# Mixers of the second half: order of the turns, of the gate product and of the constants' loads

### What does this kernel compute?

```python
def _mixer(h, w_in, w_out, ...):
    proj = (h @ w_in).astype(jnp.float32)
    da_q, da_k, da_v, ml_qk, ml_v, ml_o, ml_g = jnp.split(proj, SPLIT_IDX, axis=-1)
    y_da = _diff_attention(da_q, da_k, da_v, ...)      # 4 heads, ends in a norm of each head
    y_ml = _mlstm(ml_qk, ml_v, ml_o, ml_g, ...)
    return jnp.concatenate([y_da, y_ml], axis=-1) @ w_out

def _mlstm(...):                                       # chunked there, whole rows in the kernel
    ...
    h = num / jnp.maximum(jnp.abs(den), jnp.exp(-m))[..., None]
    h = _rmsnorm(h, norm_g).reshape(B, S, ML_WIDTH)    # of each of 4 heads of 128
    return jax.nn.sigmoid(o) * h
```

### What does the change do?

- VE and CS are put in another order, so that what the first stages need lies in front: 365 of 921 columns of VE and 416 of 2080 of CS. Only these are loaded at the start. The rest, and the broadcast row `final`, are issued in mla after its fifth unit. Waits for them are added where they are first used (the ones in mla, in the second experts' routing and in the entry of the second half are not shown).
- The pooling matrix loses a quarter that is never read: 1536 instead of 2048 columns.
- In the mixers the first two attention chunks are turned after `sums(0)` on TensorE, ahead of `gate_rows(1, 1)`, and their parts are made earlier on ScalarE and VectorE; ScalarE's `hi` of unit 14 moves behind the turned chunks, and its `weights(2)` ahead of `scores(3)`.
- The gate is multiplied in by two instructions of 128 x 512 (`gated`) before the norm's factors, and `close` is one instruction a block in place of four. GpSimd makes the factors of two heads at once. `sums` has one small instruction less.
- The recurrence of one block is turned into two banks, two chunks each, with a signal for each bank; the turn of block 0 moves into the middle of `out(0, 1)`.

```diff
@@ -28,22 +28,22 @@
 
 VEC = {}
 _o = 0
-for _n, _w in [("pool_norm", 8), ("kv_in", 8), ("attn", 8), ("ffn0", 8), ("ffn1", 8),
-               ("ng00", 8), ("ng02", 8), ("ng04", 8), ("ng10", 8), ("ng12", 8), ("ng14", 8),
-               ("kv_norm", 2), ("q_norm", 3), ("yg0", 8), ("yg1", 8),
+
+for _n, _w in [("pool_norm", 8), ("kv_in", 8), ("attn", 8), ("ffn0", 8), ("ffn1", 8), ("kv_norm", 2), ("q_norm", 3),
+               ("rw0", 320), ("rw1", 320),
+               ("ng00", 8), ("ng02", 8), ("ng04", 8), ("ng10", 8), ("ng12", 8), ("ng14", 8), ("yg0", 8), ("yg1", 8),
                ("cw0", 16), ("cw1", 16), ("cb0", 4), ("cb1", 4), ("gb0", 2), ("gb1", 2),
-               ("rw0", 320), ("rw1", 320),
                ("gw0", 64), ("gw1", 64)]:
     VEC[_n] = (_o, _w)
     _o += _w
-NVEC = _o
+NVEC, NVEC0 = _o, VEC["rw1"][0]
 CST = {}
 _o = 0
-for _n, _w in [("ident", 128), ("tri", 128), ("ones", 128), ("caus", 128), ("mask", 384),
-               ("cos", 256), ("sin", 256), ("iota", 32), ("sel", 512), ("swap", 128)]:
+for _n, _w in [("ident", 128), ("tri", 128), ("ones", 128), ("iota", 32), ("swap", 128), ("cos", 256), ("sin", 256),
+               ("mask", 384), ("caus", 128), ("sel", 512)]:
     CST[_n] = (_o, _w)
     _o += _w
-NCST = _o
+NCST, NCST0 = _o, CST["swap"][0]
 ROWS = {}
 _o = 0
 for _n, _w in [("pool_b", 1024), ("pool_scale", 1024), ("final", 1024), ("r0", 40), ("r1", 40),
...
@@ -439,8 +440,8 @@
             xsrc = W["x"].rearrange("(b p) n -> p b n", p=128)
             for b in range(2):
                 sp.dma_start(X[:, b, :], xsrc[:, b, :]).then_inc(s_x_in[b], 16)
-            sp.dma_start(VE[:, :], W["vec"]).then_inc(s_ve, 16)
-            sp.dma_start(CS[:, :], W["cst"]).then_inc(s_cs, 16)
+            sp.dma_start(VE[:, 0:NVEC0], W["vec"][:, 0:NVEC0]).then_inc(s_ve, 16)
+            sp.dma_start(CS[:, 0:NCST0], W["cst"][:, 0:NCST0]).then_inc(s_cs, 16)
             for k, stage in enumerate(STAGES):
                 for i, name in enumerate(slabs_in(stage)):
                     s = RINGS[name][0]
@@ -448,9 +449,17 @@
                         sp.wait_ge(s_unit, UNIT["ffn00"])
                     if i >= EARLY or STAGES[k - 1][:3] != "moe":
                         load_slab(sp, name)
+                    if stage == "mla" and i == 4:
+
+                        sp.wait_ge(s_ve, 16)
+                        sp.wait_ge(s_cs, 16)
+                        sp.wait_ge(s_first, 64)
+                        sp.dma_start(CS[:, NCST0:NCST], W["cst"][:, NCST0:NCST]).then_inc(s_cs, 16)
+                        sp.dma_start(VE[:, NVEC0:NVEC], W["vec"][:, NVEC0:NVEC]).then_inc(s_ve, 16)
+                        sp.dma_start(RB[:, 2, :], row_of("final")).then_inc(s_first, 16)
                 if stage == "pool":
                     for n, dst in (("pool_b", RB[:, 0, :]), ("pool_scale", RB[:, 1, :]), ("r0", RR[:, 0:40]),
-                                   ("r1", RR[:, 40:80]), ("final", RB[:, 2, :])):
+                                   ("r1", RR[:, 40:80])):
                         sp.dma_start(dst, row_of(n)).then_inc(s_first, 16)
                 if stage[:3] == "moe":
                     l = int(stage[3])
@@ -521,9 +530,9 @@
                     for z in range(2):
                         inverse_rms(mx.RSD[:, 4 * z:4 * z + 4], mx.SSD[:, 4 * z:4 * z + 4], 128, (s_ysq, 8 * l + 4 * z + 4),
                                     1.0 - lam_init(l), s_yrs)
-                    for h in range(4):
-                        inverse_rms(mx.RSM[:, 2 * h:2 * h + 2], mx.SSM[:, 2 * h:2 * h + 2], 128,
-                                    (s_nsq, 8 * l + 2 * h + 2), 1.0, s_nrs)
+                    for z in range(2):
+                        inverse_rms(mx.RSM[:, 4 * z:4 * z + 4], mx.SSM[:, 4 * z:4 * z + 4], 128,
+                                    (s_nsq, 8 * l + 4 * z + 4), 1.0, s_nrs)
                 for b in range(2):
                     inverse_rms_of_halves(SM[:, 6 + b:7 + b], (SM[:, 4 + b:5 + b], SM[:, 26 + b:27 + b]),
                                           post_place(stage)[2] ** -2.0, (s_psq, 4 * j + 2 * b + 2), s_prs)
@@ -548,7 +557,9 @@
             return t
 
         def pe_pool(pe):
-            M = slab("pm")[:, 0:2048].rearrange("p (b g t) -> p b g t", b=2, g=4)
+
+            M0 = slab("pm")[:, 0:1024].rearrange("p (g t) -> p g t", g=4)
+            M1 = slab("pm")[:, 1024:1536].rearrange("p (g t) -> p g t", g=4)
             PW = slab("pool_w")[:, 0:2048].rearrange("p (a d) -> p a d", a=8)
 
             def out(g):
...
@@ -1253,11 +1266,13 @@
 
             def turn_recurrence(b):
 
-                pe.wait_ge(s_ymn, 8 * l + 4 * b + 4)
-                pe.wait_ge(s_mem, 4 * l + 4)
+                pe.wait_ge(s_ymn, 2 * l + b + 1)
+                pe.wait_ge(*((s_ym, 4 * l + 4) if b else (s_mem, 4 * l + 4)))
                 for i in range(4):
-                    t = pe.transpose(PS[:, 6 + b, i * 128:i * 128 + 128], mx.YM[:, b, i * 128:i * 128 + 128], ident)
-                t.then_inc(s_yt, 1)
+                    t = pe.transpose(PS[:, 6 - 2 * b + i // 2, (i % 2) * 128:(i % 2) * 128 + 128],
+                                     mx.YM[:, b, i * 128:i * 128 + 128], ident)
+                    if i % 2:
+                        t.then_inc(s_yt, 1)
 
             def out(k, b, done=None, before=None):
 
@@ -1315,18 +1330,17 @@
             gate_rows(1, 0)
             decays(1)
             sums(0)
+            turn_attention(0)
             gate_rows(1, 1)
             decays(2)
             sums(1)
-            turn_attention(0)
             turn_attention(1)
             decays(3)
             out(0, 0)
             sums(2)
             sums(3)
             out(1, 0)
-            out(0, 1, s_unit)
-            turn_recurrence(0)
+            out(0, 1, s_unit, lambda: turn_recurrence(0))
             turn_recurrence(1)
             out(2, 0)
             out(3, 0, s_half)
...
@@ -1744,7 +1759,7 @@
                                (s_ysq, 8 * l + 2 * h + b + 1))
 
                 def attention_turned(z):
-                    ac.wait_ge(s_yt, 4 * l + z + 1)
+                    ac.wait_ge(s_yt, 6 * l + z + 1)
 
                     ac.wait_ge(s_unit, u0 + 11)
                     for i in range(2):
@@ -1753,9 +1768,10 @@
                                       scale=ve(f"yg{l}")[:, c:c + 1]).then_inc(s_oh, 1)
 
                 def recurrence_turned(b):
-                    ac.wait_ge(s_yt, 4 * l + 3 + b)
                     for i in range(4):
-                        ac.activation(HTH[:, b, 4 + i, :], PS[:, 6 + b, i * 128:i * 128 + 128], ACT.Copy,
+                        if i % 2 == 0:
+                            ac.wait_ge(s_yt, 6 * l + 2 + 2 * b + i // 2 + 1)
+                        ac.activation(HTH[:, b, 4 + i, :], PS[:, 6 - 2 * b + i // 2, (i % 2) * 128:(i % 2) * 128 + 128], ACT.Copy,
                                       scale=ve(f"yg{l}")[:, 4 + i:5 + i]).then_inc(s_oh, 1)
 
                 def decays(h):
@@ -1813,8 +1829,8 @@
                 column(1)
                 outs(1)
                 column(2)
+                weights(2)
                 scores(3)
-                weights(2)
                 probs(3)
                 column(3)
                 outs(2)
@@ -1829,11 +1845,11 @@
                 hi(u0 + 13)
                 decays(1)
                 sums(0)
-                hi(u0 + 14)
+                attention_turned(0)
                 decays(2)
-                attention_turned(0)
                 attention_turned(1)
                 sums(1)
+                hi(u0 + 14)
                 decays(3)
                 ac.wait_ge(s_unit, u0 + 12)
                 for b in range(2):
...
@@ -2438,9 +2457,9 @@
                                                 ALU.subtract).then_inc(s_ol, 1)
 
                 def recurrence_turned(b):
-                    dv.wait_ge(s_oh, 8 + 12 * l + 4 * b + 8)
                     for i in range(4):
-                        dv.scalar_tensor_tensor(HTL[:, b, 4 + i, :], PS[:, 6 + b, i * 128:i * 128 + 128],
+                        dv.wait_ge(s_oh, 8 + 12 * l + 4 + 4 * b + (i | 1) + 1)
+                        dv.scalar_tensor_tensor(HTL[:, b, 4 + i, :], PS[:, 6 - 2 * b + i // 2, (i % 2) * 128:(i % 2) * 128 + 128],
                                                 ve(f"yg{l}")[:, 4 + i:5 + i], HTH[:, b, 4 + i, :].bitcast(F32), ALU.mult,
                                                 ALU.subtract).then_inc(s_ol, 1)
 
@@ -2467,25 +2486,31 @@
                     o = PS[:, 4 + h % 2, 0:258].rearrange("p (b n) -> p b n", b=2)
                     dn = SM[:, 64 + 2 * h:66 + 2 * h]
                     dv.wait_ge(s_ms, 4 * l + h + 1)
-                    dv.tensor_scalar(dn, o[:, :, 128], -1.0, None, ALU.mult).then_inc(own.up(), 1)
+                    dv.scalar_tensor_tensor(dn, o[:, :, 128], -1.0, mx.NT[:, :, h], ALU.mult, ALU.max).then_inc(own.up(), 1)
                     settle()
```

(41 more changed lines are left out.)

### What did one profiled run look like?

How to read it: one execution, slowest core, us unless ns; L and a number is a source line. 1 busy time by engine, 2 the same in 40 slices (tenths; PEclk the granted TensorE clock), 3 DMA queues, 4 the chain that set the end, 5 groups by cost and what they waited for, 6 DMA issues and landing times.

```text
span 2102.9 us, 38516 instructions
## 1 busy us (share of the span) xinstructions
PE 1962.4 (93%) x17260; PEld 1447.4 (69%) x17260; DVE 831.5 (40%) x1335; ACT 634.5 (30%) x1064; POOL 63.2 (3%) x103
## 2 busy tenths in 40 slices
PE   6999889898999999888889999999999999999998
PEld 5544344445875444444459988879988998878997
DVE  3111111104641111111155546875545554776552
ACT  2000000004430000000054436664435443665441
POOL 0000000000000000000020000010000000011000
PEclk8999999998999999999999999999999999999999
DMA  9999999997569999999965545336545555424551
GB/s 390 425 427 426 427 427 427 427 427 287 221 243 420 426 426 426 426 427 427 427 270 211 181 160 183 135 116 211 186 173 200 193 180 180 158 101 175 185 189 65
DMA packets 57058, 599.80 MB, mean 285 GB/s; under 512 B 6576, under 2 KB 6832, under 8 KB 9776
## 3 DMA queue, kind: packets, MB, share of 16 engines
q1 hardware_dynamic: 55728, 593.79, 71.0%
q10 hardware_dynamic: 1152, 3.41, 0.6%
HBM read 596.12 MB, written 1.05 MB: 284 GB/s over the span
## 4 chain that ended last, share of the span: by engine, by line
PE 73%; DMA 16%; DVE 6%; issue 2%; ACT 2%; POOL 0%; DVEq 0%; SPq 0%; POOLq 0%; ACTq 0%
PE PS L538 14%; PE PS L540 14%; PE PS L539 14%; PE PS L681 14%; DMA RING<-in_w_down 14%; PE PS L651 7%; PE PS L709 2%; PE PS L626 2%; DMA WK<-in_w_down 2%; DVE SPLIT L1876 1%; PE PS L547 1%; ACT JK L1360 1%; PE PS L604 0%; DVE WK L2139 0%; DMA RING<-in_pm 0%
## 5 line engine op out<-in xcount | busy, mean ns | idle before, releaser
L1876 DVE TENSOR_TENSOR SPLIT<-RING,SPLIT 128x2048 fp32r<-128x2048 f32 (+2 forms) x178 | 399.9, 2257 | 181.9 <-ACT SPLIT L1366 181.8
L681 PE MATMUL PS<-RING,WK 128*32 128x512 f32 x800 | 359.1, 603 | 49.1 <-DMA RING<-in_w_down 27.5
L538 PE MATMUL PS<-HTH,SPLIT 128*128 128x256 f32 x1344 | 383.9, 286 | 0.0
L540 PE MATMUL PS<-HTH,SPLIT 128*128 128x256 f32 x1344 | 380.3, 283 | 0.0
L539 PE MATMUL PS<-HTL,SPLIT 128*128 128x256 f32 x1344 | 380.3, 283 | 0.0
L1366 ACT ACTIVATE SPLIT<-RING 128x2048 fp32r<-128x2048 f32 (+2 forms) x178 | 333.5, 1888 | 78.3 <-DMA RING<-in_units 77.4
L681 PEld LDWEIGHTS PS<-RING,WK 128*32 128x32 f32 x800 | 84.9, 111 | 286.6 <-issue 255.0
L538 PEld LDWEIGHTS PS<-HTH,SPLIT 128*128 128x128 f32 x1344 | 257.8, 192 | 1.9 <-issue 1.3
L539 PEld LDWEIGHTS PS<-HTL,SPLIT 128*128 128x128 f32 x1344 | 257.9, 192 | 0.5
L540 PEld LDWEIGHTS PS<-HTH,SPLIT 128*128 128x128 f32 x1344 | 257.8, 192 | 0.0
L1511 ACT ACTIVATE WK<-PS 128x128 f32<-128x128 f32 x64 | 17.8, 278 | 710.6 <-PE PS L651 706.0
(11 more groups left out here) (323 smaller groups left out, 2088.9 us busy)
## 6 DMA issues: line engine op xcount, KB each, us to landing
RING<-in_units SPq DMA_DIRECT2D x171, 1024.0 KB, 4.8
RING<-in_w_up SPq DMA_DIRECT2D x54, 2048.0 KB, 36.4
RING<-in_w_down SPq DMA_DIRECT2D x52, 2048.0 KB, 34.5
RING<-in_w_gate SPq DMA_DIRECT2D x44, 2048.0 KB, 34.4
WK<-in_w_gate SPq DMA_DIRECT2D x20, 2048.0 KB, 35.8
WK<-in_w_up SPq DMA_DIRECT2D x10, 2048.0 KB, 39.7
WK<-in_w_down SPq DMA_DIRECT2D x10, 2048.0 KB, 32.6
RING<-in_units SPq DMA_DIRECT2D x4, 768.0 KB, 15.1
```

What stands on the lines that cost most here:

```text
L538: pe.matmul(out, ll, rh, start=start, stop=False)
L540: return pe.matmul(out, lh, rh, start=False, stop=stop)
L681: t = pe.matmul(PS[32 * i:32 * i + 32, 4 + h, :], mo.HE[:, pb, 32 * f:32 * f + 32], v[:, c, 512 * h:512 * h + 512], start=f == 0, stop=f == 3)
L1876: dv.tensor_tensor(unit_part(u, 1), loaded(u), unit_part(u, 0).bitcast(F32), ALU.subtract).then_inc(s_lo, 1)
```

### How long did it take before?

| what | value |
|---|---|
| time, median of 3 runs | 2103.39 us (2101.13 to 2105.05) |
| profiled execution | 2104.84 us, its span 2102.9 us |
| busy: TensorE, VectorE, ScalarE, GpSimd | 93%, 40%, 30%, 3% of the span |
| mean granted TensorE clock | 0.983 |
| moved by DMA | 599.80 MB, mean 285 GB/s |
| GB/s in the first 9 of 40 slices (52.6 us each) | 390, 425, 427, 426, 427, 427, 427, 427, 427 |
| GB/s in the next four slices | 287, 221, 243, 420 |
| chain that ended last | TensorE 73%, DMA 16%, VectorE 6%, ScalarE 2% |
| in it, loads of the experts' down weights | 14% and 2% |

### Faster or slower?

About level: a run takes 0.31% less time than it did.

| | before | changed |
|---|---|---|
| time, median of 9 runs | 2101.13 us (2099.79 to 2105.33) | 2096.33 us (2095.08 to 2097.51) |
| span of the profiled execution | 2102.9 us | 2093.7 us |

The ratio is 0.9969 (95% interval 0.9958 to 0.9979): 6.5 us less, between 4.4 and 8.8. The two profiled executions lie 9.2 us apart.

The account below looks back on a forecast made before the run. Weight streaming was taken to bound the kernel up to about 510 us, and a chain through TensorE, ScalarE, GpSimd and VectorE each mixer's end. 2103.4 - 4.4 (loads) - 4.0 (mixers) = 2095 us, range 2089 to 2101 us.

Parts of the forecast that it names:

- The loads: Head of the queue before the first experts' weights: 1.92 MB fewer at 412 to 427 GB/s, gain 4.4 us.
- The loads are free in mla: 1.66 MB come back in mla, at 221 to 287 GB/s behind units wanted some 20 us later, at no cost.
- the attention's earlier turn: In each mixer on TensorE: removes most of a 1.23 us wait and some 1.8 us of slow matmuls, 3 us.
- Credit 2 us a mixer: Mixer's end: the rest follows VectorE, so 2 us of TensorE's 3 are credited a mixer, 4 us in all.
- the way to a slower time: Block 0 turned inside the output projection: TensorE waits for the close, loses its clock; mla's constants delay units; 2108 us, slower 0.03.
- The premultiplied gate: Mixer's close: one shorter product a block is left, while two products of half a microsecond or so are added before.

### Why the prediction held in its sum and missed in one step

The forecast was 8.4 us less (2103.4 to 2095 us); measured were 6.5 us less (4.4 to 8.8), at 2096.33 us. The main cause is two gains that add. Fewer bytes stand ahead of the first experts' weights, in a stretch that is bound by its loads: with the late loads alone the kernel took 3.8 us less (1.9 to 5.9, by the ratio 0.9982). And a chain through ScalarE and VectorE at the end of each of the two mixers is shorter, by 2.4 and 2.3 us in the traces: with the mixers' part alone the kernel took 3.6 us less (1.5 to 5.5, by the ratio 0.9983).

1. *The loads: 1.92 MB fewer at the head of a stretch that streams at 412 to 427 GB/s, 4.4 us.* (The prediction's own division gives 4.5 us.) Right in kind, and the measured 3.8 us agree within their interval. In the two profiled executions the first experts end 4.5 us earlier. That this pair comes so near is in part luck: the stretch ends between 504.5 and 509.3 us in five executions with the late loads in mla, and at 509.4 and 511.6 us in two with all loads ahead of it, so one pair does not size this gain to better than some 2 us. With 1.66 MB of these loads issued among the experts' weights it ended at 512.5 us. There the first matmul of the experts started at 44.5 us, and in two kernels with the late loads in mla at 44.3 and 44.9 us, whose stretch ended at 506.8 and 504.5 us. So the bytes count there, and the start of TensorE does not show in the end. The queue moved 426 GB/s from 60 to 500 us. The Trainium skill ("HBM Reference", Specifications) gives about 425 GB/s for a core that streams alone; the trace agrees.
2. *The loads are free in mla.* Right: mla took 98.77 us after 98.74, with the 832 KB landing 19 us after their issue.
3. *Mixers: the attention's earlier turn removes most of a wait of 1.23 us and of 1.8 us of slow matmuls on TensorE, 3 us.* This step failed. The wait fell to 0.45 us, but the clock was at half after it all the same (0.50, that is 1.2 of 2.4 GHz), so 0.8 of the 3 us went. And that is not what shortened the mixers: with the attention's turn put back and the rest of the change kept they took 112.58 and 112.57 us, against 112.54 and 112.57, or 112.44 at the full clock that this run had. The prediction counted what TensorE waits for at its first stop. Behind it lies a second stop, the close (VectorE's last products on the recurrence, with the norm's factors), and what TensorE gains ahead of it is waited away there. In the changed kernel, at half clock, TensorE waits 0.27 us there, and with the mixers' part alone, where it kept the full clock, 1.73 us; the mixer takes 112.54 and 112.43 us. In the changed kernel VectorE is busy until 92.6 us from the mixer's mark, with a split and the first gate product, before it begins the sums that lead to the close; in the kernel before, it waited 0.85 us at that place for TensorE.
4. *Credit 2 us a mixer, since VectorE sets the end.* The size was near (2.38 and 2.32 us in the traces), but the parts were others, so it was in part luck. VectorE's chain is what became shorter, by 1.18 us ahead of the close and 1.18 us from the close to the gains of the next stage (10.01 us before, 8.83 changed). Put back one at a time and read at the same clock: ScalarE's old order (the exponentials of the fourth head ahead of copying the third head's turned weights) delays the close by 0.5 us; the close in four instructions a block makes the second part 9.27 us, and one signal for each block in place of each bank 9.14 us. The turn in the middle of the output projection costs time: without it that part took 8.40 us, and the mixer 111.99 us in place of 112.44. This is, in small, the way to a slower time that the prediction named: TensorE does wait there for the close. But its clock did not fall behind that wait, as the matmuls that follow start 0.23 us apart.
5. *The premultiplied gate leaves one shorter product a block, at the price of two added ones of half a microsecond or so.* Right in kind: the close went from 2.19 to 1.29 us for both blocks, and the added products take 0.68 us each. The second stands where VectorE waits for the norm's factors anyway. The first stands ahead of the sums; in a mixer without the two products and with TensorE at half clock VectorE waited 0.65 us there for TensorE, so at half clock this one costs nothing either. At full clock VectorE does not wait there, and the product is on the chain. In the Trainium skill ("VectorE: DVE Perf Modes", The TRN2 errata) an f32 add of two tensors with N columns takes (N + 151) cycles of 0.96 GHz, 691 ns for 512 columns. By this formula 128 columns would take 291 ns, an estimate. The trace agrees for products of two tensors, with 0.69 and 0.29 us. So part of an instruction's time is the same whatever its length, and two of 512 columns pay it twice where eight of 128 pay it eight times.

Left open: the parts undone singly do not make up the 2.35 us of a mixer. Ahead of the close the order gives 0.5 us and the attention's turn 0.1 us of 1.18. Two sums in a row take 1.93 us there in place of 2.32, with one instruction less each; no run put that back. From the last sums to the close it is 0.3 us longer than before (2.28 in place of 1.97 us); GpSimd makes the factors of two heads at once there, which no run put back either. Behind the close the single parts make 0.44 and 0.31 us, less 0.43 us for the turn's place; the rest of 1.18 was not separated. Each of these sizes is from one execution. Four mixers with all parts of the change and the full clock reach the gains within 0.02 us of each other, which is less than any of them.

### What carries over to other kernels?

At the head of a stretch that is bound by its loads, count every byte that the stretch does not need, broadcast rows with the size that they have on chip, and move it to a stretch whose queue has room; an earlier start of the engine is no measure of it. Before a wait is credited, look for the next wait on the same engine, and for what the other engine does until then: if that one is busy anyway, the first wait may be worth next to nothing. Here one of 1.15 us, put back at the full clock, cost the mixer 0.1 us. And where a program runs the same stage twice, two parts can be undone in one run, one in each; compare them with stages of the same clock.

### What did the runs show of the hardware?

TensorE's clock in the mixer differed between executions without any change there. In the changed kernel it was at half in both mixers after waits of 0.28 and 0.45 us; with the mixers' part alone, the same waits (0.28 and 0.45 us) left it at full. Some eight matmuls then started 0.43 us apart, or 0.23, and the mixer took 112.54 or 112.43 us: here 3.4 us at half clock cost 0.1 us, as VectorE was busy meanwhile. And the stretch of the first experts, bound by loads, differed by up to 4.8 us between executions of the same loads, more than either part of the change gained.
